# A hybrid GLA and sliding-window decoder layer on 8 cores: gate sums over whole blocks in the state pass, and a last phase of three column groups by rows

## The chip, the cores and the metric

The kernel runs on the 8 cores of one Trainium2 chip, one program on all of them with other inputs. Cores 2b and 2b+1 hold the first and the second 2048 tokens of batch element b. There is no exchange between cores: every core that holds a second half computes the state of the first half for itself, and the others do the same work on zeros. The metric is the device time of the slowest core in microseconds (us), as the median of several executions.

## The reference, cut to what matters

```python
proj = x @ w_in          # q_g k_g v_g g_g gk_lo | q_s k_s v_s, 4368 columns
gk = log_sigmoid(gk_lo @ w_gk2 + b_gk) / 16
# GLA, 4 heads, dk 128, dv 256: state' = exp(sum gk) * state + sum k_dec v^T
#   k_dec(t) = k(t) * exp(sum of gk behind t); o = q.state + causal part
# sliding window 128, 16 query heads, 2 kv heads, a learned sink for each head
mix = concat(gla_out, swa_out) @ w_out
x = layer_norm(ALPHA * x + mix)
hdn = square(relu(x @ w_up))       # 2048 -> 8192
x = layer_norm(ALPHA * x + hdn @ w_down)
```

A state of dk x dv is all that the GLA of the second half needs from the first half, and the last 128 tokens' k_s and v_s are all that the window needs.

## The kernel before, in words

Everything is recorded into one list of operations for each engine (PE, ACT, DVE, POOL, SP), in program order. `Prog.add` finds the waits from which pieces of a buffer an operation reads and writes, so each engine runs strictly in the order in which the operations were recorded. DMAs of weights and of transposed x are issued by POOL (they cast float32 to bf16 on the way), those of x rows, constants and y by SP. Each DMA names a stream, and a DMA waits for the one before it on its stream: a POOL DMA that waits holds all that stand behind it in POOL's order.

**Weights.** `WR` (the ring, 16384 columns) takes four weight pieces of 4096 columns. `load_w` and `release_w` call `issue_w`, which issues the next loads of the plan as soon as their place in the ring is free, never more than `wcap` in all. `XR[0]` and `XR[1]` hold transposed x, the hidden layer or the mixed heads in turn.

**State pass, `prev_state`.** 2048 earlier tokens in 4 blocks of 512, the last tokens first (`blocks`). For each block: `x_rows` transposes x on PE (two halves of 32 transposes each) and ACT and DVE copy it out; `gates` makes gk_lo; `decays` makes exp and ln of it for each of 4 heads on ACT, and DVE runs a scan for each head with the pattern `pat_f`, which is 0 at each 128th column so that the sum starts anew for each chunk of 128; then the chunk sums are scaled into `negcC` (L451) and added up from behind with one tiny addition for each chunk (L453 to L455). `keys` computes k for 4 heads (16 matmuls each), makes exp(c/16 + negcC) with four ACT instructions of 128 columns for each head (L472 to L474), multiplies on DVE into `kd_tmp` (L475), and `rows` transposes that on PE one head later. `sums` forms x^T k_dec, 16 groups of 4 matmuls, added up in `m_part`. In the order of PE, `sums(b, 0..7)`, `x_rows(b+1, 0)`, `gates(b+1)`, `sums(b, 8..15)`, `decays(b+1)`, `x_rows(b+1, 1)`, `keys(b+1)` follow one another. For block 0, k_s and v_s of the last 128 tokens are computed between the heads' keys and the first sums (L496 to L504), with weights in `wkv_prev` (in EX, where half of `m_part` goes afterwards). At the end the sums times the V weights give the state.

**Own tokens, `do_pass`,** twice for 1024 tokens: projections and both mixers, the output projection, the first LayerNorm, then the MLP in 4 slices `s` of 2048 hidden columns. In a slice, 32 units of 16 matmuls go up into `hdn`, reading `mixT`, and 32 units of 16 matmuls go down, for q (512 of the output's columns) and t (128 tokens), each followed by an addition into `acc[t]` on DVE (and bn_stats in the last slice). In the last slice of the last pass (`rows`), q 0 and q 1 run over all t; then for each t the units of q 2 and q 3 run one after the other, followed by `ln2`: bn_aggr, two instructions of 2048 columns on DVE (`centre`, `rescale`) and the DMA of y.

## Time and profile before

| | |
|---|---|
| time, median of 3 executions | 2823.77 us (2822.16 to 3043.3) |
| the profiled execution's own time | 2822.92 us |
| its span (slowest core, first to last instruction) | 2821.4 us |
| spans of the cores | 2810.8 to 2821.4 us |
| PE busy | 2726.7 us, 97% |
| DVE busy | 1013.9 us, 36% |
| ACT busy | 630.1 us, 22% |
| DMA | 256.24 MB moved, mean 91 GB/s |

The profiled execution's time is 1.5 us over its span, and 0.85 us under the median. "Busy" of PE counts matmuls whose ends are modelled. A line number in a row is often that of a helper: L292 is any matmul, L295 any transpose, L312 any activation, L315 a DVE tensor_tensor, L323 a scalar_tensor_tensor, L335 any DMA. Buffers tell more: `xreg` is XR, `wring` WR, `racc` RA, `rext` EX, `rexu` EY, `ps` a PSUM bank. `[1.44 <-DVE rexu L315]` behind a row means that the engine stood idle for 1.44 us before it, until that work was done.

### The profile page before, as it was taken

The page shows a single profiled execution, that of the slowest core. Times are in us where ns is not written, and L with a number is a line of the kernel's source. Part 1 is how long each engine was busy: PE and PEld are TensorE (multiplying, and loading weights), DVE is VectorE, ACT ScalarE, POOL GpSimd, SP SyncE. Part 2 cuts the span into 40 slices and gives each one's busy share as a digit, 9 for nine tenths or more (in the row PEclk, how much of TensorE's full clock was granted, in tenths as well). Part 3 has the DMA queues.
Part 4 walks back from the last instruction along what each step waited for, and adds up shares of the span by engine and source line. Part 5 has one row for each costly group of instructions (what it writes and reads, how often), then busy time and mean ns, then how long its engine had stood idle before and what let it go on. Part 6 is the DMA issues. An engine that isn't in the chain of part 4 may idle for free.

```text
span 2821.4 us, 37826 instructions; the slowest of 8 cores (2810.8 to 2821.4 us)
## 1 busy us (share of the span) xinstructions
PE 2726.7 (97%) x14367; PEld 1363.0 (48%) x14608; DVE 1013.9 (36%) x1480; ACT 630.1 (22%) x1347; POOL 125.1 (4%) x227
## 2 busy tenths in 40 slices
PE   6999999999999999999999999999999999999987
PEld 3446674444444444444444676444444444444433
DVE  2553545751211212121257444582211211221138
ACT  3434655331001001001003555332101101100100
POOL 2000000000000000000000000000000000000000
PEclk9999999999999999999999999999999999999998
DMA  9674445635454354445578334734354344335342
GB/s 153 84 122 75 78 89 99 144 78 92 69 88 75 60 90 75 75 69 89 83 121 194 75 63 104 159 81 90 60 90 77 73 74 91 75 60 90 75 75 120
DMA packets 50913, 256.24 MB, mean 91 GB/s; under 512 B 4656, under 2 KB 21552, under 8 KB 22192
## 3 DMA queue, kind: packets, MB, share of 16 engines
q0 software_dynamic: 44400, 211.47, 45.1%
q1 hardware_dynamic: 6336, 42.35, 4.2%
q8 instruction: 120, 1.97, 0.3%
q14 instruction: 57, 0.47, 0.1%
HBM read 448.47 MB, written 16.78 MB: 165 GB/s over the span
## 4 chain that ended last, share of the span: by engine, by line
PE 90%; DVE 4%; issue 2%; ACT 2%; DMA 2%; POOL 0%; DVEq 0%; ACTq 0%; POOLq 0%; SPq 0%
PE ps L292 88%; PE ps L295 1%; DVE racc L323 1%; ACT racc L312 1%; DVE racc L449 1%; DMA rexu<-w_kv 1%; DMA y<-racc 1%; DVE racc L315 0%; DMA wring<-w_down 0%; ACT rext L312 0%; ACT racc L327 0%; DVE rext L315 0%; DVE bnst L967 0%; ACT small L312 0%; DVE rexu L315 0%
## 5 line engine op out<-in xcount | busy, mean ns | idle before, releaser
L292 PE MATMUL ps<-wring,xreg 128*128 128x512 bf16 (+1 forms) x6594 | 1234.8, 346 | 12.2 <-DMA wring<-w_down 7.1
L292 PE MATMUL ps<-xreg,wring 128*128 128x512 bf16 (+1 forms) x5443 | 1200.8, 380 | 14.6 <-ACT racc L312 5.2
L292 PEld LDWEIGHTS ps<-wring,xreg 128*128 128x128 bf16 x6688 | 651.3, 98 | 583.0 <-issue 23.9
L292 PEld LDWEIGHTS ps<-xreg,wring 128*128 128x128 bf16 (+1 forms) x5568 | 539.5, 98 | 654.1 <-issue 21.0
L312 ACT ACTIVATE tmpr<-ps 128x512 f32<-128x512 f32 (+1 forms) x320 | 177.9, 556 | 1407.2 <-PE ps L292 1404.6
L315 DVE TENSOR_TENSOR xreg<-tmpr 128x512 bf16<-128x512 f32 x256 | 177.1, 692 | 705.0 <-ACT tmpr L312 705.0
L315 DVE TENSOR_TENSOR racc<-racc,ps 128x512 f32<-128x512 f32 x240 | 164.8, 687 | 507.9 <-PE ps L292 455.9
L323 DVE SCALAR_TENSOR_TENSOR racc<-racc,ps 128x512 f32<-128x512 f32 x128 | 87.8, 686 | 221.9 <-PE ps L292 221.6
L323 DVE SCALAR_TENSOR_TENSOR racc<-racc,small,rext 128x2048 f32<-128x2048 f32 x64 | 149.5, 2338 | 4.4 <-DVE racc L323 2.0
L292 PE MATMUL ps<-xreg 128*128 128x512 bf16 (+1 forms) x532 | 114.5, 373 | 0.6
L312 ACT ACTIVATE small<-small 128x1 f32<-128x1 f32 x192 | 38.7, 202 | 321.2 <-DVE small L826 312.4
L312 ACT ACTIVATE racc<-racc 128x512 f32<-128x512 f32 x128 | 80.0, 628 | 9.4 <-ACT racc L312 0.7
L292 PEld LDWEIGHTS ps<-xreg 128*128 128x128 bf16 x544 | 52.9, 98 | 60.4 <-issue 0.8
L335 POOL DMA_DIRECT2D wring<-w_up x64 | 33.8, 528 | 990.5 <-PE ps L292 988.1
L292 PE MATMUL ps<-racc 128*128 128x512 bf16 (+2 forms) x345 | 69.0, 339 | 3.4 <-DVE racc L329 2.2
L312 ACT ACTIVATE rext<-ps 128x512 bf16<-128x512 f32 x128 | 65.7, 604 | 26.1 <-PE ps L292 26.1
L335 POOL DMA_DIRECT2D wring<-w_down x64 | 33.9, 529 | 846.9 <-PE ps L292 846.9
L312 ACT ACTIVATE rext<-rext 128x512 f32<-128x512 f32 x64 | 40.3, 630 | 78.5 <-DVE rext L315 75.6
L315 DVE TENSOR_TENSOR rext<-rext,masks_b 128x512 bf16<-128x512 bf16 x128 | 52.1, 423 | 10.0 <-ACT rext L312 5.5
L323 DVE SCALAR_TENSOR_TENSOR rexu<-ps,small,racc 128x256 bf16<-128x256 f32 x64 | 31.0, 484 | 64.9 <-ACT small L312 64.9
L295 PE MATMUL ps<-ident_b,rexu 128*128 128x128 bf16 x448 | 41.0, 220 | 11.3 <-DVE rexu L315 8.5
L292 PEld LDWEIGHTS ps<-racc 128*128 128x128 bf16 x352 | 31.9, 98 | 35.2 <-issue 4.4
(94 smaller groups left out, 934.0 us busy)
## 6 DMA issues: line engine op xcount, KB each, us to landing
wring<-w_up POOLq DMA_DIRECT2D x64, 1024.0 KB, 10.1
wring<-w_down POOLq DMA_DIRECT2D x64, 1024.0 KB, 10.0
wring<-w_gla POOLq DMA_DIRECT2D x26, 1024.0 KB, 9.4
racc<-x_own SPq DMA_DIRECT2D x16, 1024.0 KB, 12.6
y<-racc SPq DMA_DIRECT2D x16, 1024.0 KB, 4.2
xreg<-xT_prev POOLq DMA_DIRECT2D x16, 512.0 KB, 32.1
xreg<-xT_own POOLq DMA_DIRECT2D x16, 512.0 KB, 16.2
wring<-w_qs POOLq DMA_DIRECT2D x8, 1024.0 KB, 10.8
```

What stands on the lines that cost most here:

```text
L292: P.add("pe", lambda h: h.matmul(out, lhsT=lhsT, rhs=rhs, start=start, stop=stop), [lhsT, rhs], [out])
L295: P.add("pe", lambda h: h.transpose(out, in_, ident_b[:]), [in_, ident_b[:]], [out])
L312: P.add("act", lambda h: h.activation(out, in_, func, **kw), rd, wr)
L315: P.add("dve", lambda h: h.tensor_tensor(out, in0, in1, op), [in0, in1], [out])
L323: P.add("dve", lambda h: h.scalar_tensor_tensor(out, in0, scalar, in1, op0, op1), rd, [out])
L335: P.add(q, lambda h: h.dma_start(out=out, in_=in_), reads, writes, stream=stream)
L449: hh.tensor_tensor_scan(o, d0, d1, 0.0, ALU.mult, ALU.add), [pat_f[:, :], tf],
```

## The change

In the state pass:

- The scan runs on over the whole block of 512: `pat_f` is set to ones by a DVE memset at the start, and the pattern with the zeros is loaded by SP after the last block (the own passes need it). `negcC` has one column for each block, made by one scaling and, from the second block on, one addition. The exp in `keys` is one ACT instruction of 512 columns for each head.
- In block 0 all eight copies of `x_rows` are on DVE.
- The k_s and v_s projections of the last 128 tokens come after block 1's keys. Their weights lie in XR[0], in the place of the last x block (rows of 256 columns), and are loaded behind the x of block 1. The x of the last block, the masks and the first V weights are issued after these projections, and so are the next two pieces of the ring.

In the own passes:

- `issue_x(3)` for `issue_x(2)` in the down loops (it acts only in the last slice of the first pass, where 8 pieces of x are queued).
- In the last slice of the last pass q 0 alone runs over all t. The weights of q 1 and q 2 (four pieces) are loaded by POOL into the other x region, which `mixT` held until the last unit up; those of q 3 come by the ring. Then for each t the units of q 1, 2 and 3 run, followed by `ln2_last`. For the last t it works in two halves of 1024 columns, each half with a DMA of its own.

```diff
-        wkv_prev = EX[:, 0:4096].rearrange("p (k n) -> p k n", n=256)
+        wkv_prev = XV[0][:, :, 512:768]
...
-            dma("sp", "c3", pat_f[:], scanpat, [], [pat_f[:]])
+            memset(pat_f[:], 1.0)
...
                 wks = [load_w(w_gla[h * 3][:, 0:2048], 16, 128) for h in range(4)]
+                queue_half(xT_prev, 1, 0, 1, 0)
+                issue_x(4)
                 load_piece("c8", wkv_prev, w_kv[:, 0:4096])
-                queue_half(xT_prev, 1, 0, 1, 0)
                 queue_half(xT_prev, 0, 1, 0, 0)
-                queue_half(xT_prev, 0, 0, 0, 1)
-                issue_x(12)
-                dma("pool", "c6", masks_b[:].rearrange("p a b -> p (a b)"), masks, [], [masks_b[:]])
-                wcap[0] = 6
+                issue_x(4)
...
-                        cp("act" if tq % 2 else "dve", x_tok[:, tq, kg2 * 1024:(kg2 + 1) * 1024], bkb)
+                        cp("act" if tq % 2 and b else "dve", x_tok[:, tq, kg2 * 1024:(kg2 + 1) * 1024], bkb)
...
-                    ts(negcC[:, :, s0:s0 + 4], c_f.rearrange("p h (c t) -> p h c t", t=128)[:, :, s0:s0 + 4, 127],
-                       -1.0 / 16.0, None, ALU.mult, ALU.bypass)
-                    for j in range(s0 + 3, s0 - 1, -1):
-                        if b > 0 or j < 7:
-                            tt(negcC[:, :, j], negcC[:, :, j], negcC[:, :, (j + 1) % 8], ALU.add)
+                    ts(negcC[:, :, b], c_f[:, :, s0 * 128 + 511], -1.0 / 16.0, None, ALU.mult, ALU.bypass)
+                    if b:
+                        tt(negcC[:, :, b], negcC[:, :, b], negcC[:, :, b - 1], ALU.add)
...
-                        for j in range(4):
-                            act(tf[:, j * 128:(j + 1) * 128], c_f[:, h, (s0 + j) * 128:(s0 + j + 1) * 128], AF.Exp,
-                                bias=negcC[:, h, s0 + j:s0 + j + 1], scale=1.0 / 16.0)
+                        act(tf, c_f[:, h, s0 * 128:s0 * 128 + 512], AF.Exp, bias=negcC[:, h, b:b + 1], scale=1.0 / 16.0)
...
                     if b == 0:
+                        bk = next_bank()
+                        for kc in range(16):
+                            mm(bk[:, 0:128], wkv_prev[:, kc, 0:128], blocks[0][:, kc, 384:512], kc == 0, kc == 15)
+                        ks_copies(bk, 0, 128)
+                        bk = next_bank()
+                        for kc in range(16):
+                            mm(bk[:, 0:128], blocks[0][:, kc, 384:512], wkv_prev[:, kc, 128:256], kc == 0, kc == 15)
+                        cp("act", vs[:, 0, :], bk[:, 0:128])
+                        queue_half(xT_prev, 0, 0, 0, 1)
+                        issue_x(4)
+                        dma("pool", "c6", masks_b[:].rearrange("p a b -> p (a b)"), masks, [], [masks_b[:]])
                         for h in range(2):
                             load_piece(f"wo{h}", wv_prev[h], w_gla[h * 3 + 1])
+                        wcap[0] = 6
+                        if wplan is not None:
+                            issue_w()
...
+                dma("sp", "c3", pat_f[:], scanpat, [], [pat_f[:]])
...
+                def ln2_last(t):
+                    mu, rs = stats(t)
+                    rows = slice(tok0 + t * 128, tok0 + (t + 1) * 128)
+                    cuts = [slice(0, D)] if t < 7 else [slice(0, 1024), slice(1024, D)]
+                    for c in cuts:
+                        stt(acc[t][:, c], acc[t][:, c], mu, gbc[:, c], ALU.subtract, ALU.mult)
+                    for i, c in enumerate(cuts):
+                        stt(acc[t][:, c], acc[t][:, c], rs, bbc[:, c], ALU.mult, ALU.add)
+                        dma("sp", f"z{t}" if i else f"y{t}", y[rows, c], acc[t][:, c], [acc[t][:, c]], [])
...
-                    for q in range(2 if rows else 4):
+                    early = [[], []]
+                    if rows:
+                        for i in range(4):
+                            wv = XR[(p + 1) % 2][:, i * 4096:(i + 1) * 4096].rearrange("p (k n) -> p k n", n=512)
+                            load_piece(f"wo{i}", wv, w_down[s * 8 + 2 + i])
+                            early[i // 2].append((None, wv))
+                    for q in range(1 if rows else 4):
                         wd = down_w(q)
-                        issue_x(2)
+                        issue_x(3)
...
-                        wds = [down_w(q) for q in (2, 3)]
+                        wds = early + [down_w(3)]
                         for t in range(8):
-                            for i in range(2):
-                                down_unit(2 + i, t, wds[i])
-                            drive(ln2(t))
+                            for i in range(3):
+                                down_unit(1 + i, t, wds[i])
+                            ln2_last(t)
```

## Rows read from the trace of the kernel before

**Rows 1.** Spans and granted clocks of two cores, from the list of all cores

```profile
core 0: 2821.4 us, clock 0.991
core 5: 2810.8 us, clock 0.996
```

**Rows 2.** What PE waited for, whole span: total us, times, longest us

```profile
PE ps L295 <- DVE rexu L315: 8.5, 5, 3.2
```

**Rows 3.** Timeline, block 0: start us, us, engine, line, operation, count, idle before

```profile
22.88 2.12 PE L292 MATMUL ps<-xreg,rexu 128*32 128x512 bf16 x16 [4.38 <-DMA rexu<-w_kv]
...
28.61 1.01 ACT L327 COPY racc<-ps 128x1024 bf16<-128x1024 bf16 x1 [0.69 <-PE ps L295]
...
29.52 0.69 ACT L312 ACTIVATE racc<-ps,negb 128x512 f32<-128x512 f32 x1
```

**Rows 4.** Timeline, block 0: scans, chunk sums, first exps, and PE behind them

```profile
31.04 5.12 DVE L449 TENSOR_TENSOR_SCAN racc<-pat_f,racc 128x512 f32<-128x512 f32 x4 [2.57 <-ACT racc L312]
...
36.55 0.71 DVE L315 TENSOR_TENSOR negcC<-negcC 128x4 f32<-128x4 f32 x3
37.35 2.44 ACT L312 ACTIVATE racc<-racc,negcC 128x128 f32<-128x128 f32 x8 [2.52 <-DVE negcC L315]
...
39.57 0.58 PE L295 MATMUL ps<-ident_b,rexu 128*128 128x128 bf16 x4 [3.21 <-DVE rexu L315]
...
39.95 4.47 PE L292 MATMUL ps<-xreg,wring 128*128 128x512 bf16 x10
...
46.41 3.62 PE L292 MATMUL ps<-xreg,wring 128*128 128x512 bf16 x16
```

**Rows 5.** Timeline, block 1: the same chain, and the sums behind it

```profile
77.08 0.98 DVE L315 TENSOR_TENSOR negcC<-negcC 128x4 f32<-128x4 f32 x4
77.99 1.29 DVE L329 COPY racc<-ps 128x1024 bf16<-128x1024 bf16 x2
...
79.53 0.69 DVE L315 TENSOR_TENSOR rexu<-ps,racc 128x512 bf16<-128x512 f32 x1 [0.25 <-ACT racc L312]
80.48 0.38 PE L295 MATMUL ps<-ident_b,rexu 128*128 128x128 bf16 x4 [1.44 <-DVE rexu L315]
...
90.25 7.07 PE L292 MATMUL ps<-racc 128*128 128x512 bf16 x31 [0.75 <-DVE racc L329]
```

**Rows 6.** Timeline, POOL: the issue that waited for block 1's last x piece

```profile
56.23 0.74 POOL L335 DMA_DIRECT2D xreg<-xT_prev  x1 [2.71 <-DMA xreg<-xT_prev]
```

**Rows 7.** Timeline, last slice down: PE and the ring's loads

```profile
2679.92 58.87 PE L292 MATMUL ps<-wring,xreg 128*128 128x512 bf16 x266
2680.75 0.53 POOL L335 DMA_DIRECT2D wring<-w_down  x1 [13.41 <-PE ps L292]
...
2744.56 3.57 PE L292 MATMUL ps<-wring,xreg 128*128 128x512 bf16 x8 [5.77 <-DMA wring<-w_down]
...
2749.44 51.66 PE L292 MATMUL ps<-wring,xreg 128*128 128x512 bf16 x228 [1.30 <-DMA wring<-w_down]
```

**Rows 8.** DMA view, 2675 to 2760 us in 40 slices of 2.125 us: written GB/s

```profile
GB/s 0 0 0 54 181 197 66 8 0 0 0 0 0 0 0 19 181 173 131 154 220 116 0 0 0 0 0 0 15 170 158 158 162 227 96 0 8 0 0 0
```

**Rows 9.** Timeline, the last two tiles on DVE, and the last DMA

```profile
2800.72 0.68 DVE L315 TENSOR_TENSOR racc<-racc,ps 128x512 f32<-128x512 f32 x1
...
2802.12 0.67 DVE L315 TENSOR_TENSOR racc<-racc,ps 128x512 f32<-128x512 f32 x1
...
2804.05 2.35 DVE L323 SCALAR_TENSOR_TENSOR racc<-racc,small,rext 128x2048 f32<-128x2048 f32 x1
...
2808.84 0.68 DVE L315 TENSOR_TENSOR racc<-racc,ps 128x512 f32<-128x512 f32 x1
...
2817.18 0.33 SPq L335 DMA_DIRECT2D y<-racc  x1
```

**Rows 10.** DMA view, start: two issues of SP and POOL, KB each, us to landing

```profile
pat_f<-scanpat SPq DMA_DIRECT2D x1, 256.0 KB, 3.3
rexu<-w_kv POOLq DMA_DIRECT2D x1, 128.0 KB, 17.1
```

More of the change, by code:

```diff
@@ L258, in build_program @@
         x1b = [EY[:, i * 2048:(i + 1) * 2048] for i in range(2)]
+        XV = [XR[i][:, :].rearrange("p (k t) -> p k t", k=16) for i in range(2)]
         x_tok = RA[:, 12288:20480].rearrange("p (t e) -> p t e", e=2048)
@@ L268, in build_program @@
         bbc = f32v(EX, 4096, 2048)
-        XV = [XR[i][:, :].rearrange("p (k t) -> p k t", k=16) for i in range(2)]
         acc = [f32v(RA, t * 4096, 2048) for t in range(8)]
@@ L495, in prev_state @@
                 rows = keys(0)
-                bk = next_bank()
-                for kc in range(16):
-                    mm(bk[:, 0:128], wkv_prev[:, kc, 0:128], blocks[0][:, kc, 384:512], kc == 0, kc == 15)
-                ks_copies(bk, 0, 128)
                 rows(3)
-                bk = next_bank()
-                for kc in range(16):
-                    mm(bk[:, 0:128], blocks[0][:, kc, 384:512], wkv_prev[:, kc, 128:256], kc == 0, kc == 15)
-                cp("act", vs[:, 0, :], bk[:, 0:128])
                 for b in range(4):
@@ L986, in do_pass @@
                     if rows:
-                        wds = [down_w(q) for q in (2, 3)]
+                        wds = early + [down_w(3)]
                         for t in range(8):
-                            for i in range(2):
-                                down_unit(2 + i, t, wds[i])
-                            drive(ln2(t))
-                        for wd in wds:
-                            release_w(wd[0][0])
-                            release_w(wd[1][0])
+                            for i in range(3):
+                                down_unit(1 + i, t, wds[i])
+                            ln2_last(t)
+                        for wi, _ in wds[2]:
+                            release_w(wi)
                 late.extend(lns)
@@ L1000, in record @@
                 do_pass(p)
-            P.add("sp", lambda h: h.nop(), [T("stream", f"y{t}") for t in range(8)], [])
+            P.add("sp", lambda h: h.nop(), [T("stream", f"{c}{t}") for c in "yz" for t in range(8)], [])
             return wlog
```

## The prediction

> **What bounds the kernel now.** I read the engines' busy time and the granted clock first (table above): PE is busy for 97% of the span, so time can only come from where PE stands still or runs slowly, and from what follows its last matmul. The list of PE's waits then says where it stands still. In the state pass it waits 8.5 us in all for DVE's `kd_tmp` [rows 2], besides the first loads, and the timelines show these waits one by one [rows 3 to 5]. At the end it waits for the ring's weights [rows 7], and after its last matmul at 2749.44 + 51.66 = 2801.1 us the span goes on for 20.3 us, which is DVE working off a backlog and the last DMA of y [rows 9]. In between (some 2500 us) the change touches only the issue of eight x pieces. The two ends, without the wait for the very first loads, are all there is to gain: at most some 45 us, 1.6%.
>
> **The end of the kernel.** *The ring's stall goes.* In the last slice, q 3's weights can be issued only when q 1 has left the ring, so PE waits 5.77 and 1.30 us for them and then runs its matmuls at half the clock (8 in 3.57 us, 446 ns each) [rows 7]. Undisturbed, the 272 matmuls of 17 units take 58.87 us (266 of them have records), 0.216 us each, a unit 3.46 us [rows 7]. The 512 matmuls of the slice take 110.8 us and would end at 2679.92 + 110.8 = 2790.7 us, not 2801.1: 10.4 us.
>
> *Five loads at once take its place.* The POOL queue now holds the ring's last piece (q 3) and then the four pieces for q 1 and q 2, all of which wait for the last unit up, so they are issued from 2680.75 us on. A single piece takes about 10 us, and a pair 15 us (seven slices of 2.125 us) [rows 8]. A further piece of 1.05 MB adds 5 us by the pair, and 6.1 us by the mean of the pair's five full slices, 172 GB/s. The third of the five (q 1's second) lands after 20 to 22 us, at 2703 us at the latest, and is needed after q 0's eight units, at 2707.6 us. The fifth lands after 30 to 34.4 us, at 2710.8 to 2715.2 us, and is needed halfway into q 2's first unit, at 2707.6 + 3.46 + 1.73 = 2712.8 us. So a stall of 0 to 2.4 us comes back; I take 1.2 us, the middle. A wait of 1.44 us in block 1 left the clock alone (the matmuls behind it ran at 0.22 us) [rows 5], so no clock is charged for it.
>
> The Trainium skill (DMA: Bandwidth & Descriptors, "Queues, rings and completion order") says that descriptors of one ring are taken in ring order, but that a later one may finish its write before an earlier one. By order alone the sum stands; by overtaking, q 1's pieces would be late, which is the third rival below.
>
> *The backlog on DVE goes.* With two units a row, one tile costs DVE 2808.84 - 2800.72 = 8.12 us, while PE needs 2 x 3.46 = 6.9 us for it, so DVE falls behind and PE's end is not the end. A unit costs DVE 2802.12 - 2800.72 = 1.40 us [rows 9]. With three units a tile costs 9.52 us against PE's 10.4 us: DVE keeps up, and only the last tile's work is left after PE's end. That is 0.1 us to the addition, 1.93 us from it to `centre` (2804.05 - 2802.12), four halves of 1024 columns at half of 2.35 us with small gaps, 5.1 us, 0.1 us to the issue, and the DMA. A DMA of 1 MB takes 2821.4 - 2817.18 = 4.2 us [rows 9], one of 256 KB from the same queue 3.3 us [rows 10]; between them I take 3.7 us for 512 KB. Sum 10.9 us, where it was 20.3 us. The two halves themselves bring little: whole, the same part is 2 x 2.35 + 0.2 + 4.2 = 9.1 us against 8.8 us.
>
> New end by these terms: 2790.7 + 1.2 + 10.9 = 2802.8 us, 18.6 us earlier.
>
> **The state pass, block 0.** *Start of the gates:* they wait for their weights, which landed 17.1 us after the issue behind 2 MB of x [rows 3, 10]. The 256 KB of `pat_f` leave the start. They landed within 3.3 us, mostly before the x data came, so the gain is between 0 and 256 KB at 172 GB/s, 1.5 us; I take 0.5. The memset lies in time in which DVE has nothing to do. *Copies:* ACT's copy ran until 29.62 us and held the first exp [rows 3]; with it on DVE, the exp starts when its matmul is done, some 0.55 us earlier. DVE has four copies more, of half the length of those on ACT, before its first scan. *Chunk sums:* the three additions go (36.55 to 37.35 us): 0.8 us. *Exp:* four instructions of 0.305 us lie before the first product; one of 512 columns costs what the exp in rows 3 does, 0.69 us: 0.6 us less [rows 3, 4]. The chain to `kd_tmp` is 0.5 + 0.55 + 0.8 + 0.6 = 2.45 us shorter, and PE, which waited 3.21 us, resumes 2.45 us earlier after a wait of 1.2 us. *Clock:* behind the 3.21 us, ten matmuls took 4.47 us, and the 16 of that head 6.4 us until 46.41, where 16 take 3.62 us later [rows 4]. With a wait of 1.2 us, less than the 1.44 us that cost no clock [rows 5], the clock should stay: 2.7 us.
>
> *k_s and v_s moved.* They filled PE while the last `kd_tmp` was made, and take 2.3 us (32 matmuls). At the old place PE now has the waits that blocks 1 to 3 show (0.9 us, then 0.75 us before the sums); at the new one they fill the 0.75 us [rows 5]. I charge 0.9 us net. Their copies there (three on ACT, two on DVE) lie beside PE work. Queued behind them on POOL are the last block's x, the masks, two V weights and two ring pieces, 6.4 MB, which used to be issued at the start or two blocks later. At 172 GB/s they take 37 us; x, first in the order, is there 16 us after the issue and needed about 37 us after it. The two ring pieces leave the crowd at block 3. The weights of k_s and v_s land later than before but are needed some 30 us later.
>
> Block 1's x, on the other hand, now stands ahead of 1 MB of these weights: its last piece landed at 56.2 us [rows 6] and comes some 6 us earlier, at 50 us; the new PE order asks for it at about 53 us. So the loads don't eat the gain, with 3 us to spare. The rows written for k_s and v_s are 512 B now; the Trainium skill (DMA: Bandwidth & Descriptors, "Specifications") sets the limit for full rate at just 512 B, and no row here shows such a load.
>
> **Blocks 1 to 3.** Four additions (0.98 us) become one, and the first product waits on DVE then, not on ACT: it comes behind two copies of 1.29 us. These start 0.7 us earlier, at 77.3 us, and end at 78.6 us, where the product started at 79.53 us [rows 5]. PE's wait of 1.44 us shrinks by 0.9 us, and so in the two blocks after it (1.3 us each): 2.6 us.
>
> State pass: -2.45 - 2.7 + 0.9 - 2.6 = -6.9 us. With the end, -25.5 us: the profiled execution's 2822.9 becomes 2797.4, and with the 0.85 us by which the median lies over it, **2798 us**. The longer reach of `issue_x` I cost at nothing: the pieces are needed 80 us later, behind full PE work; without that cover a piece of 512 KB would cost some 3 us.
>
> **Rivals.**
> *No slow clock anywhere.* Core 5 has a clock of 0.996 and a span of 2810.8 us [rows 1]. If after the change the slowest core is one like it, some 20 us off that (the sum without the clock's 2.7 us and part of the stall's 3 us) gives 2791 us of span, 2792 as a time. For it: the waits behind which core 0 slowed are shortened. Against: the first loads' waits stay. Chance 0.15.
> *The state pass gives little:* the clock falls behind the shorter wait too, or block 1's x lands late by what PE gained. Then 4 to 6 us of the 6.9 are gone: 2803. Chance 0.13.
> *q 1's weights are late:* the five loads share the bandwidth and land together, at about 2714 us. PE then waits 6.7 us at 2707.6 and loses some 3 us of clock as in rows 7: 8.5 us more than in the sum, 2806. Chance 0.15.
> *Slower than before:* the same five loads run at well under the rate of rows 8, because all eight cores ask for 10 MB of HBM reads in the same moment. 5.24 MB must land within 32 us for no stall; the gain of 25 us is eaten when they need 58 us, below some 95 GB/s, and at 80 GB/s (66 us) the time would be 2831. Against it: the lowest full slice in rows 8 is 131 GB/s. Chance 0.02.
>
> **How the numbers follow.** The forecast itself has 0.55, with a range of its own of 2793 to 2803 (the bounds: stall 0 to 2.4, gates 0 to 1.5, the last DMA 3.3 to 4.2, and 2 us for the cores' spread). Over all cases the range is 2789 to 2808. About 2% (56 us) is what a measurement of this kernel can tell from no change; no case but a broken one gets there: faster 0.01, same 0.97, slower 0.02.
>
> **What the profile of the changed kernel would show.** PE's list of waits without `w_down` over 2.4 us, and the last matmul within 12 us of the end; DVE idle between tiles in the last 80 us; the wait for `kd_tmp` in block 0 near 1.2 us with matmuls of 0.22 us behind it, and near 0.5 us in blocks 1 to 3. I am wrong if PE's wait for q 1 or q 2 is over 3 us, if a wait for x appears in block 1 or 3, or if the middle 2500 us change.

## The result, and the profile after

The changed kernel takes 2798.76 us (median of four executions, 2797.45 to 2802.79). Against the kernel before the ratio is 0.9917, 95% interval 0.9893 to 0.9941: 0.8% faster, some 24 us. (Many executions, of the kernel before above all, were disturbed, up to 3372 us, and the ratios and all that follows leave these out.) The kernel before takes 2822 to 2827 us, and once 2846. The profiled executions are 2822.92 and 2798.56 us, 24.4 us apart, and so are their spans.

Where the 24.4 us went is best read from four stretches, for each core: up to the first matmul of the own tokens, from there to the first unit down of the last slice, from there to PE's last matmul, and the tail behind it. This table is worked out from the cores' timelines:

```
us                     own tokens start   middle            last slice   tail   span
before, core 0               186.5        2493.4               121.2     20.3   2821.4
after,  core 0               178.3        2496.6               112.1     10.1   2797.0
before, mean of 8            184.9        2492.0 (2489-2494)   119.5     20.2   2816.7
after,  mean of 8            177.5        2491.5 (2487-2497)   112.5     10.2   2791.6
```

The two ends gain 7.4 and 17.0 us on the mean of the cores, and the middle 0.5, within its scatter. The slowest core is not the same one in each execution: the cores' spans lie 10.6 us apart before and 12.3 us after, as the list of cores has it.

```profile
core 0: 2797.0 us, clock 0.996
core 1: 2785.2 us, clock 0.999
...
core 3: 2796.0 us, clock 0.998
...
core 5: 2784.7 us, clock 0.998
...
core 7: 2796.5 us, clock 0.997
```

**Block 0 of the state pass,** timeline of core 0 (it answers to rows 3 and 4: start, duration, engine, operation, count, idle before):

```profile
23.60 2.12 PE L292 MATMUL ps<-xreg,rexu 128*32 128x512 bf16 x16 [4.54 <-DMA rexu<-w_kv]
...
25.80 1.28 ACT L327 ACT_TABLE_LOAD   x1 [25.80 <-PE ps L292]
...
27.10 0.58 ACT L327 CAST rexu<-ps 128x512 bf16<-128x512 f32 x1
...
29.20 0.69 ACT L312 ACTIVATE racc<-ps,negb 128x512 f32<-128x512 f32 x1 [1.51 <-PE ps L292]
...
30.71 5.11 DVE L447 TENSOR_TENSOR_SCAN racc<-pat_f,racc 128x512 f32<-128x512 f32 x4 [0.93 <-ACT racc L312]
...
35.93 0.17 DVE L319 TENSOR_SCALAR negcC<-racc 128x4 f32<-128x4 f32 x1
36.19 1.33 ACT L312 ACTIVATE racc<-racc,negcC 128x512 f32<-128x512 f32 x2 [1.70 <-DVE negcC L319]
37.02 1.30 DVE L315 TENSOR_TENSOR rexu<-ps,racc 128x512 bf16<-128x512 f32 x2 [0.92 <-ACT racc L312]
37.85 0.38 PE L295 MATMUL ps<-ident_b,rexu 128*128 128x128 bf16 x4 [1.25 <-DVE rexu L315]
38.07 3.62 PE L292 MATMUL ps<-xreg,wring 128*128 128x512 bf16 x16
```

PE waits 1.25 us for `kd_tmp`, not 3.21, and the 16 matmuls behind it take 3.62 us, at the full 2.4 GHz. From the gates' first matmul to this point it is 14.25 us, where it was 39.57 - 22.88 = 16.69 us [rows 3, 4]. The table load of ACT, which stood in front of the first copies before, now stands in front of the gates' copy, beside 32 transposes, and delays nothing: the copy is done at 27.68 us and PE asks for it at 28.67.

**Block 1,** the same chain (rows 5):

```profile
71.78 0.17 DVE L319 TENSOR_SCALAR negcC<-racc 128x4 f32<-128x4 f32 x1
72.06 0.17 DVE L315 TENSOR_TENSOR negcC<-negcC 128x4 f32<-128x4 f32 x1
72.16 1.29 DVE L329 COPY racc<-ps 128x1024 bf16<-128x1024 bf16 x2
...
73.36 1.52 DVE L315 TENSOR_TENSOR rexu<-ps,racc 128x512 bf16<-128x512 f32 x2
74.30 0.38 PE L295 MATMUL ps<-ident_b,rexu 128*128 128x128 bf16 x4 [0.29 <-DVE rexu L315]
...
83.16 1.95 PE L292 MATMUL ps<-xreg 128*128 128x128 bf16 x32
...
84.94 7.07 PE L292 MATMUL ps<-racc 128*128 128x512 bf16 x32
```

The wait of 1.44 us is 0.29 us, and in blocks 2 and 3, where it was 1.29, it is 0.13 us at most. The moved projections (83.16) take the place of the 0.75 us before the sums.

**The last slice down and the tail,** core 0 (rows 7 and 9). The first fence is POOL and PE; the second begins with the last addition and shows what is left behind the last matmul:

```profile
2674.86 27.79 PE L292 MATMUL ps<-wring,xreg 128*128 128x512 bf16 x128
...
2675.70 0.53 POOL L335 DMA_DIRECT2D wring<-w_down  x1 [13.41 <-PE ps L292]
...
2676.26 2.16 POOL L335 DMA_DIRECT2D xreg<-w_down  x4
...
2702.49 5.34 PE L292 MATMUL ps<-xreg 128*128 128x512 bf16 x24
...
2709.04 1.89 PE L292 MATMUL ps<-xreg 128*128 128x512 bf16 x8 [1.21 <-DMA xreg<-w_down]
...
2710.77 3.62 PE L292 MATMUL ps<-wring,xreg 128*128 128x512 bf16 x16
```

```profile
2787.01 0.69 DVE L315 TENSOR_TENSOR racc<-racc,ps 128x512 f32<-128x512 f32 x1 [0.75 <-PE ps L292]
...
2788.97 4.87 DVE L323 SCALAR_TENSOR_TENSOR racc<-racc,small,rext 128x1024 f32<-128x1024 f32 x4
...
2792.78 1.53 SPq L335 DMA_DIRECT2D y<-racc  x2
```

The five loads are there, and PE waits 1.21 us once, halfway into q 2's first unit (24 matmuls from `xreg` have run: 16 of q 1 and 8 of q 2). DVE waits 0.75 us for PE before the last addition, so it has no backlog. The tail is 10.1 us.

### The profile page after: what moved, and what is told of

Its sections match the earlier page's. It is cut to its first block, busy times and chain, and to the rows that moved or that the text cites. A ratio compares the mean times of both kernels' runs of the same rounds, so it can differ in the third digit from the quotient of the medians.

```text
span 2797.0 us, 38012 instructions; the slowest of 8 cores (2784.7 to 2797.0 us)
## 1 busy us (share of the span) xinstructions
PE 2736.8 (98%) x14608; PEld 1361.5 (49%) x14608; DVE 1014.7 (36%) x1475; ACT 617.2 (22%) x1295; POOL 125.7 (4%) x227
## 4 chain that ended last, share of the span: by engine, by line
PE 93%; DMA 2%; DVE 2%; ACT 2%; issue 1%; POOL 0%; DVEq 0%; ACTq 0%; POOLq 0%; SPq 0%
PE ps L292 91%; PE ps L295 2%; DMA xreg<-w_down 1%; ACT racc L312 1%; DMA rexu<-w_kv 1%; DVE racc L323 1%; DMA y<-racc 1%; ACT rext L312 0%; DVE racc L447 0%; DVE rext L315 0%; POOL xreg L335 0%; DVE racc L315 0%; ACT small L312 0%; ACT rexu L312 0%; DVE racc L329 0%
## 5 line engine op out<-in xcount | busy, mean ns | idle before, releaser
L292 PE MATMUL ps<-wring,xreg 128*128 128x512 bf16 (+1 forms) x6432 | 1182.7, 345 | 0.3 <-DVE racc L323 0.3
L292 PEld LDWEIGHTS ps<-wring,xreg 128*128 128x128 bf16 x6432 | 625.7, 98 | 543.3 <-issue 12.2
L292 PEld LDWEIGHTS ps<-xreg,wring 128*128 128x128 bf16 (+1 forms) x5568 | 539.2, 98 | 654.0 <-issue 20.3
L292 PE MATMUL ps<-xreg 128*128 128x512 bf16 (+2 forms) x832 | 174.2, 369 | 1.2 <-DMA xreg<-w_down 1.2
L323 DVE SCALAR_TENSOR_TENSOR racc<-racc,small,rext 128x2048 f32<-128x2048 f32 (+1 forms) x66 | 149.7, 2273 | 4.6 <-DVE racc L323 2.2
L292 PEld LDWEIGHTS ps<-xreg 128*128 128x128 bf16 x832 | 79.7, 98 | 92.1 <-issue 2.5
## 6 DMA issues: line engine op xcount, KB each, us to landing
xreg<-xT_own POOLq DMA_DIRECT2D x16, 512.0 KB, 17.8
```

Source lines behind the costliest of these rows:

```text
L292: P.add("pe", lambda h: h.matmul(out, lhsT=lhsT, rhs=rhs, start=start, stop=stop), [lhsT, rhs], [out])
L323: P.add("dve", lambda h: h.scalar_tensor_tensor(out, in0, scalar, in1, op0, op1), rd, [out])
```

## The experiments

All of them were compared with the kernel before, on one chip for each group: e_start, e_end, e_two and e_order in the first, e_sums, e_moves, e_whole and e_late in the second, e_lean and e_late2 in the third. The changed kernel itself was not timed in the second and third groups; the kernel before was in all three, with medians of 2825.2, 2823.9 and 2824.5 us, so times of different groups are comparable to some 1.3 us. The means of the stretches, worked out as above, stand here for all:

```
us, mean of 8 cores   own start  middle            last slice  tail   time of a run
before                  184.9    2492.0              119.5     20.2   2822 to 2827
after                   177.5    2491.5 (2487-2497)  112.5     10.2   2798.8
e_start                 178.0    2491.3              118.6     19.8   2815.6
e_end                   185.2    2491.6              111.6     10.2   2808.8
e_two                   177.8    2492.9              110.7     18.8   2806.5
e_order                 177.7    2493.6 (2487-2497)  110.7     10.2   2798.8
e_sums                  177.4    2491.7              118.5     20.0   2816.8
e_moves                 184.1    2492.8              119.4     20.0   2824.6
e_whole                 177.4    2490.9              112.3     11.7   2800.6
e_late                  176.9    2490.6 (2490-2492)  110.7     10.3   2791.2
e_late2                 177.3    2490.8 (2490-2492)  110.7     10.5   2792.2
e_lean                  177.3    2489.7 (2488-2491)  110.7     10.2   2792.0
```

The last column is the median time. For e_late it rests on two executions alone, and the same kernel was therefore timed again as e_late2.

### Each end by itself: e_start and e_end

e_start takes `prev_state` and what stands ahead of it from the changed kernel and `do_pass` from the one before; e_end the other way round. (`issue_x(3)` thus belongs to e_end.) Of each edit against the changed kernel one line is shown:

```diff
-                    for q in range(1 if rows else 4):
+                    for q in range(2 if rows else 4):
...
```

```diff
-            memset(pat_f[:], 1.0)
+            dma("sp", "c3", pat_f[:], scanpat, [], [pat_f[:]])
...
```

> The state pass of the change with the end of the kernel before. My theory (the two ends are worth what they are worth, one by one, and the middle 2490 us are the same on the mean of the cores): the own tokens start at 177.5 us on the mean of the cores, as in the changed kernel, against 184.9 before; time 2816, which is 7 to 8 under the kernel before. Rival (what the state pass gains is given back in the middle, where core 0 of the changed kernel lost 3.2 of its 8.3 us): the stretch from the own tokens' first matmul to the last slice down is over 2494 us on the mean of the cores, and the time is 2819 or more.

> The end of the change with the state pass of the kernel before. My theory: PE waits 0 to 4 us for the five loads and nowhere else in the last slice, the last matmul is 10 to 11 us before the end of the span, and the time is 2805 to 2807 (17 to 18 under the kernel before). Rival (the two parts share a gain, for example because a shorter start moves where the clock falls): e_start and e_end together give 3 us more or less than the whole change's 24.

Measured: e_start has a ratio of 0.9967 (0.9957 to 0.9978), 9 us under the kernel before; 2815.6 us were measured where 2816 were expected, and the own tokens start at 178.0 us on the mean. e_end has 0.9944 (0.9927 to 0.9961), 16 us; PE waits 0 to 2.3 us for the loads, and the tail is 10.2 us. Its time is 2 us over what I had expected, and I have no better reason for that than the cores' scatter. The two add up to 25 us, the whole change has 23 to 24: the parts don't share a gain. The middle is 2491.3 and 2491.6 us: the rival that the state pass's gain is given back there has fallen. Core 0's loss of 3.2 us in the middle was one draw from a scatter, 5 us wide in the profile of the kernel before and 10 us wide in those of the changed kernel and of e_start and e_end; what scatters is shown with e_late.

### Stall and backlog at the end: e_two

```diff
-                            load_piece(f"wo{i}", wv, w_down[s * 8 + 2 + i])
+                            load_piece(f"wo{i}", wv, w_down[s * 8 + 4 + i])
...
-                    for q in range(1 if rows else 4):
+                    for q in range(2 if rows else 4):
...
-                        wds = early + [down_w(3)]
+                        wds = early
...
-                            for i in range(3):
-                                down_unit(1 + i, t, wds[i])
+                            for i in range(2):
+                                down_unit(2 + i, t, wds[i])
```

> The whole change, but q 0 and q 1 run over all t from the ring, and the four early pieces in the dead x region are those of q 2 and q 3, which run row by row as before. This takes away the stall and keeps the backlog on DVE. My theory (10 us of the end are the stall, 8 us the backlog): no wait of PE for weights, not even 1.2 us, because the early pieces have 55 us; the tiles follow one another on DVE every 8.1 us, PE's last matmul is 17 to 19 us before the end; time 2805, 7 over the changed kernel. Rival (the stall was all there was, and DVE's backlog is short once PE isn't held up): within 3 us of the changed kernel's 2798.

Measured: 2806.5 us, 7.7 over the changed kernel; the last slice takes 110.67 us on every one of the eight cores, with no wait at all, and the tail is 18.8 us. The last tiles on DVE of this kernel (core 3, timeline):

```profile
2780.66 2.35 DVE L323 SCALAR_TENSOR_TENSOR racc<-racc,small,rext 128x2048 f32<-128x2048 f32 x1
...
2788.78 2.35 DVE L323 SCALAR_TENSOR_TENSOR racc<-racc,small,rext 128x2048 f32<-128x2048 f32 x1
...
2796.90 4.87 DVE L323 SCALAR_TENSOR_TENSOR racc<-racc,small,rext 128x1024 f32<-128x1024 f32 x4
```

A tile every 8.12 us, as in rows 9, and the last one's `centre` begins 10.7 us after PE's last matmul (2786.2 us). So the early weights by themselves are worth the stall (119.5 to 110.7 us, 8.8 us on the mean), and the third column group the backlog (18.8 to 10.2 us, 8.6 us). The 1.4 us from 20.2 to 18.8 us are the last tile's cut, which e_two has too. That was the expectation, and "the stall was all" has fallen.

### The order of the five loads: e_order

```diff
-                        release_w(wi)
+                        if s == 3 and pi == 1 and u == 7:
+                            last_up = wi
+                        else:
+                            release_w(wi)
...
                             early[i // 2].append((None, wv))
+                        release_w(last_up)
```

> The whole change with one thing turned round: POOL issues the four early pieces first and the ring's last piece (q 3) behind them. My theory (the wait of 0.2 to 3.6 us on the cores is the fifth load in one queue, 5 to 6 us for each piece ahead of it): no core waits for q 2 any more, since its second piece is the fourth and lands 5 to 6 us earlier, and q 3's has 2 us longer; the time is 1 to 3 us under the changed kernel, 2796. Rival (the five share the bandwidth and land together, in no order): the wait stays as it is or moves to q 1 or q 3, and the time too.

POOL's timeline in this kernel (core 0; the first unit down began at 2673.9 us):

```profile
2672.20 0.53 POOL L335 DMA_DIRECT2D xreg<-w_down  x1 [10.88 <-PE ps L292]
2672.95 0.53 POOL L335 DMA_DIRECT2D xreg<-w_down  x1 [0.22 <-issue]
2673.74 0.53 POOL L335 DMA_DIRECT2D xreg<-w_down  x1 [0.26 <-issue]
2674.72 0.53 POOL L335 DMA_DIRECT2D xreg<-w_down  x1 [0.46 <-issue]
2675.24 0.54 POOL L335 DMA_DIRECT2D wring<-w_down  x1
```

Measured: the last slice is 110.67 us on all eight cores, where the changed kernel had 111.0 to 116.3, with waits of 0 to 3.6 us. The DMA view of core 0 gives the times from issue to landing, for the changed kernel and for e_order (median of the four early pieces, and the ring's piece):

```profile
xreg<-w_down POOLq DMA_DIRECT2D x4, 1024.0 KB, 24.5
wring<-w_down POOLq DMA_DIRECT2D x1, 1024.0 KB, 9.7
```

```profile
xreg<-w_down POOLq DMA_DIRECT2D x4, 1024.0 KB, 18.6
wring<-w_down POOLq DMA_DIRECT2D x1, 1024.0 KB, 30.2
```

The ring's piece landed after 9.7 us where it stood first and after 30.2 us where it stood last. So the five were served in the order of their issue, and the rival of shared bandwidth has fallen. (The Trainium skill, DMA: Bandwidth & Descriptors, "Queues, rings and completion order", says in a paragraph on the queues of SP and ACT that descriptors are taken in ring order but that a later one may finish its write first. These loads are POOL's; the trace shows the order and no overtaking that would cost anything.) Turning the order did two things at once, which this run doesn't separate: the pieces that q 1 and q 2 need have one load less ahead of them, and they are issued 3.1 us earlier against the first unit down (1.7 us ahead of it, not 1.4 us behind), as POOL no longer waits in front of them for the ring's place. By the 6 us that each load ahead costs here (an estimate: 33 us for five, 9.7 for the first), the first alone covers a wait of 3.6 us, and the second 3.1 us of it. (The early pieces can start before the last unit up ends because each of them lies over a fourth of `mixT` only, and the last unit has read the first fourth by then; the issues lie 0.75 to 0.98 us apart, about the 0.86 us of four matmuls.) The time, though, is 2798.8 us, no less than the changed kernel's: 1.8 us less in the last slice were met by 2.1 us more in the middle, within its scatter. The stretch shows the gain, the time doesn't.

### Sums or moves: e_sums and e_moves

e_sums is the kernel before with the edits of the gate sums alone; e_moves is e_start with them undone, so that only copies, projections and loads are moved. The main lines (the scaling into one column for each block and the pattern's load after the last block go with them):

```diff
-                    for j in range(s0 + 3, s0 - 1, -1):
-                        if b > 0 or j < 7:
-                            tt(negcC[:, :, j], negcC[:, :, j], negcC[:, :, (j + 1) % 8], ALU.add)
+                    if b:
+                        tt(negcC[:, :, b], negcC[:, :, b], negcC[:, :, b - 1], ALU.add)
...
-                        for j in range(4):
-                            act(tf[:, j * 128:(j + 1) * 128], c_f[:, h, (s0 + j) * 128:(s0 + j + 1) * 128], AF.Exp,
-                                bias=negcC[:, h, s0 + j:s0 + j + 1], scale=1.0 / 16.0)
+                        act(tf, c_f[:, h, s0 * 128:s0 * 128 + 512], AF.Exp, bias=negcC[:, h, b:b + 1], scale=1.0 / 16.0)
...
-            dma("sp", "c3", pat_f[:], scanpat, [], [pat_f[:]])
+            memset(pat_f[:], 1.0)
```

> The kernel before with the gate sums over whole blocks alone: the pattern of ones, one negcC column for each block, one exp for each head; no copy, load or projection is moved. My theory (the chain is what PE waited for): PE's wait for kd_tmp in block 0 falls from 3.2 to 1.8 us, in blocks 1 to 3 from 1.3 or 1.4 us to under 0.4 us each, and the own tokens start 5.0 us earlier on the mean of the cores (1.4 + 3 x 1.1 + the slow clock's share), at 179.9 us; time about 5 us under the kernel before. Rival (the moves are what counts, since with block 1's x behind the k_s and v_s weights PE meets the loads): the own tokens start at 182 us or later, with a wait for x in block 1.

> The state pass of the change with the gate sums in chunks as before (four exps for each head, three or four additions, the pattern loaded at the start), with the end of the kernel before: only the copies in block 0, the k_s and v_s projections and the loads are moved. My theory: the own tokens start 1.5 to 2.5 us earlier than before on the mean of the cores (0.55 by the copies, 0.6 at the old place, and less than the 0.9 charged at the new one), at 182.5 to 183.4 us; PE waits 2.7 us in block 0 and 1.3 in the others. The two halves together give the 7.4 us of the whole. Rival (the parts need each other: the earlier chain only pays because block 1's x comes earlier): the moves alone give nothing and e_sums gives less than 4.

Measured: e_sums starts the own tokens at 177.4 us, as early as the whole change; e_moves at 184.1 us, 0.8 before the kernel before, where 1.5 to 2.5 had been expected, with a ratio of 0.999 (0.9967 to 1.0013). The gate sums by themselves give the whole gain of the state pass, 7.5 us where I had expected 5.0, and on top of them the moves are worth nothing. The state pass in steps, mean of the cores, worked out from the timelines:

```
us                                          before  e_sums  e_moves  after
gates' first matmul                          23.64   22.49   23.11   22.63
to the first transposes of kd_tmp            16.11   14.83   15.54   14.34
to the second (16 matmuls between)            4.96    3.70    4.42    3.67
to the first sums                             6.50    6.51    6.50    6.09
block 1 (sums 0 to sums 1)                   37.55   36.40   38.54   37.40
block 2                                      37.82   36.30   37.35   36.19
block 3                                      37.45   36.30   37.74   36.29
```

The moves save 0.5 us before the first transposes and 0.4 us before the first sums, and pay 1.0 us in block 1 for the projections put there. PE in block 0 of e_sums and of e_moves (core 2 each):

```profile
38.32 0.38 PE L295 MATMUL ps<-ident_b,rexu 128*128 128x128 bf16 x4 [1.90 <-DVE rexu L315]
38.55 3.61 PE L292 MATMUL ps<-xreg,wring 128*128 128x512 bf16 x16
```

```profile
39.91 0.58 PE L295 MATMUL ps<-ident_b,rexu 128*128 128x128 bf16 x4 [2.63 <-DVE rexu L315]
40.29 4.98 PE L292 MATMUL ps<-xreg,wring 128*128 128x512 bf16 x16
```

Behind the wait of 1.9 us 16 matmuls take 3.61 us, as on all eight cores of e_sums; behind the one of 2.6 us they take 4.98 us on this core, and 4.9 to 5.0 on four of the eight of e_moves.

### The last tile in one piece: e_whole

```diff
-                    cuts = [slice(0, D)] if t < 7 else [slice(0, 1024), slice(1024, D)]
+                    cuts = [slice(0, D)]
```

> The whole change, with the last tile not cut in two: centre and rescale over 2048 columns and one DMA of 1 MB for t 7. My theory (the halves bring little): from the last matmul to the end 10.4 to 11.2 us, where the changed kernel has 10.2; the time is within 1 us of it. Rival (the cut is what shortened the tail, as the last DMA took 3.2 us and not the 3.7 in my sum): 11.5 us or more.

Measured: a tail of 11.7 us on every core against 10.2 with the cut, and 2800.6 us, about 2 us over the changed kernel. The rival's tail came, and the cut is worth 1.5 us, not the 0.3 of my sum. The two instructions end at 2794.4 us here and the span 4.7 us later; with the cut the second DMA lands 3.2 us after the last half is done.

### The wait in the middle: e_late, and once more as e_late2

On top of e_order's edit:

```diff
-                                if t % 3:
-                                    late_step()
+                                late_step()
```

> The kernel with the turned order of loads, and with a second change: in the first pass's last slice a step of the second LayerNorm is put behind every unit of q 3, not two of three. In the changed kernel PE stands still for 5.4 us at the start of the second pass, since ACT's exp waits for y's DMA of tile 2, whose place it overwrites. My theory (DVE had 1 to 2 us idle behind each unit, so the steps can come earlier at no cost): the wait falls to under 2 us, the middle stretch to 2487 to 2489 us on the mean of the cores, the time to 2791 or 2792. Rival (DVE falls behind PE in these units, 4.0 us against 3.5, and PE pays at the banks what it gains): the wait moves into the slice and the time stays at 2796 to 2798.

> The same kernel as e_late once more, timed in more rounds beside e_lean. Theory (the wait of 5.4 us for y's DMA is what made the cores' middle stretch scatter over 10 us): the cores' spans lie within 4 us of one another again and the middle stretch at 2490 to 2491 us on the mean; time 2791, 0.988 of the kernel before. Rival (the narrow spread was chance): spans over 8 us apart, time 2795 or more.

Here is what ACT waits for at the start of the second pass, in the changed kernel (core 0) and PE behind it:

```profile
ACT racc L312 <- DMA y<-racc: 6.1, 1, 6.1
```

```profile
1499.74 0.69 ACT L312 ACTIVATE racc<-ps,negb 128x512 f32<-128x512 f32 x1 [6.10 <-DMA y<-racc]
...
1500.57 9.62 PE L292 MATMUL ps<-xreg,wring 128*128 128x512 bf16 x31 [5.39 <-ACT racc L312]
```

The first exp of the second pass writes `tmpf`, which lies in the place of tile 2 of the first pass, and that tile's y DMA has to be out. The 32 matmuls behind the wait take 9.62 us where 7.07 is full speed: a wait of 5.4 us and 2.5 us of half clock. This wait differs most between the cores: 2.5 to 5.8 us in the kernel before, 0 to 5.4 us in the changed one, 0 to 5.6 in e_order. It is not the only thing that does: at two places of the attention part, near 450 us in the first pass and near 1750 us in the second, up to 13 or 14 matmuls run at half the clock on some cores and at full clock on others, up to some 3 us each. In the kernel before that is so near 450 us on all eight cores and near 1750 us on none, in the changed one on two and on five. In e_late2:

```profile
core 0: 2789.7 us, clock 0.996
core 3: 2790.3 us, clock 0.995
core 4: 2787.6 us, clock 0.998
core 7: 2788.7 us, clock 0.997
```

It is 0.8 to 1.2 us on every core of e_late and e_late2, the spans lie within 2.7 us of one another in both, and the time is 2791.2 and 2792.2 us, with a ratio of 0.9885 (0.9868 to 0.9902) in the second: some 7 us under the times of the changed kernel and of e_order. (The changed kernel's ratio has the interval 0.9893 to 0.9941, so the ratios alone would not quite separate the two; the times, 2790.9 to 2792.7 us against 2794.6 to 2802.8, do not overlap.) What I expected of the middle's mean (2487 to 2489 us) was not there: it is 2490.6 and 2490.8. The best cores of the changed kernel (1 and 5, with waits of 2.1 us and none) were at 2487 and lose 3 us; the worst, at 2497, gains 6. Since the slowest core is the time, a narrower scatter is worth more than a better mean. The mean stays because of the clock: near 1745 us all eight cores of e_late and of e_late2 have the half-clock stretch, and core 1 of the changed kernel had none, with the same 18 us of PE's waits in the whole middle (2487.3 us there, 2490.4 on core 1 of e_late). Why it falls on all eight was not tried. The rival's price for earlier steps is small: PE's waits in the middle sum to 17.8 us on most cores, where the cores that had drawn no wait had some 16.

### Without the moves: e_lean

e_lean is e_late with the state pass of e_sums.

> The state pass of e_sums (whole-block gate sums alone, none of the moves) with the end of the change, the turned order of loads and the LayerNorm step behind every unit. My theory (the moves of copies, projections and loads add nothing to the gate sums: both start the own tokens at 177.4 us): the own tokens start within 0.7 us of e_late2's, and the time is within 1.5 us of it, 2791 to 2793. Rival (the moves are worth 1 to 2 us that scatter hid, since the wait in block 0 is 1.9 us here and 1.26 with them): 2 us or more over e_late2.

Measured: 2792.0 us, ratio 0.9885 (0.9865 to 0.9904), the same as e_late2; the own tokens start at 177.3 us in both. The version that beats both kernels needs none of the moves in the state pass.

## Why the time came as predicted, and which step of the prediction failed

2798 us was forecast, with 2789 to 2808 as the range, and 2798.8 measured. The mechanism of the two ends is borne out, but the prediction failed in a step, by its own signs: it called itself wrong if the middle 2500 us changed, and it wanted PE's list of waits without `w_down` over 2.4 us.

**The step that failed** is the middle put at nothing ("in between the change touches only the issue of eight x pieces"), with the path of core 0 in one profile priced as the path of the kernel. What the runs show in its place: the middle of each core is a draw, 2489 to 2494 us in the profile before and 2487 to 2497 in the one after, made of a wait of 0 to 6 us for y's DMA (6.5 at most, in e_two) and of stretches at half the clock, and it was 3.2 us longer on core 0. e_late took the draw of the wait away, and the time fell by 7 us. The waits for `w_down` were 2.56 us on core 7 and 0.61 and 2.97 us on core 3, 3.6 us for q 2, where over 3 us was a sign of being wrong too.

That the sum still met the time is luck in part. On core 0 it was forecast as 6.9 (state pass), 9.2 (last slice), 9.4 (tail) and 0 (middle), 25.5 us in all. Measured were 8.3, 9.1 and 10.2 us, less the 3.2 us lost in the middle: 24.4 us. The terms of the sum, one by one:

- **The ring's stall.** Forecast 10.4 us for core 0, with the slow clock behind it. Measured, without any wait, 110.67 us (e_two, e_order) where core 0 had 121.2: 10.5 us. Right; on the mean of the cores it is 8.8.
- **The five loads.** Forecast a wait of 1.2 us, between 0 and 2.4, halfway into q 2's first unit. Measured 1.21 us on core 0, at just that matmul, and 0 to 3.6 us over the cores, mean 1.4. Place and size are right, the bound was too narrow: core 3 waited 0.6 and 3.0 us and then lost some 2 us more by the clock. e_order shows that the loads are served in the order of issue and that turning it takes the wait away.
- **The backlog on DVE.** Forecast a tail of 10.9 for 20.3 us; measured 10.2. The mechanism is shown by e_two. The mis-sized term is the last tile's cut: priced at 0.3 us, worth 1.5 (e_whole). The four halves took 4.87 us, not 5.1, and the end came 3.2 us after them, not 3.8; whole, the same part took 9.6 us, not 9.1.
- **Start of the gates.** Forecast 0.5 us; the gates start at 23.5 us on the mean of the three kernels that load the pattern at the start and whose stages were read (before, e_end, e_moves), and at 22.6 us in the eight that don't. Right in kind, 0.9 us in size, and 0.4 to 1.0 within one group; on core 0 of the two profiles it is hidden by scatter (22.88 and 23.60).
- **Chain in block 0.** Forecast 1.95 us behind the gates' start, and a wait of 1.2 us; measured 1.8 us on the mean, 2.4 on core 0, and a wait of 1.25 us.
- **Clock in block 0.** Forecast 2.7 us. Right for core 0 (6.6 to 3.7 us for the stretch). But on the mean it is 1.3 us, as four of the eight cores had no slow clock there before. I had priced the slowest core of one profile and taken it for the kernel. The reason given, that a wait shorter than 1.44 us costs no clock, held in block 0 and is no rule: the trace of before has, near 454 us, waits of 1.00 and 1.36 us with slow matmuls behind them (last section).
- **k_s and v_s moved.** Forecast a loss of 0.9 us, measured 0.6 (0.4 gained, 1.0 lost). Right in size. What failed is a reading behind it: I gave weight to block 1's x coming 6 us earlier. It was not needed: e_sums, with the loads in the old order, has no wait for x either.
- **Blocks 1 to 3.** Forecast 0.9 us each, 2.6 in all. Measured in e_sums, where nothing is moved: 1.15, 1.5 and 1.15 us, 3.8 in all. The term that was off is the wait that I left standing: 0.5 us a block, where 0.29 us are left in block 1 and 0.13 in the others. In block 2 PE's wait for the last head's `kd_tmp` fell too, from 1.26 to 0.90 us.
- **The middle.** Forecast unchanged; 0.5 us shorter on the mean, 3.2 us longer on core 0. The trace of before showed the wait at the start of the second pass, 5.2 us on core 0 and 2.5 on others, and I had left it out since the change doesn't touch it. The mean hides two shifts: the half-clock stretch near 450 us went from eight cores to two, the one near 1750 us came on five.

Two numbers of the working were off without weight: four exps of 0.305 us against one of 0.69 save 0.5 us, not 0.6, and the gain would be eaten when 5.24 MB need 58 us, which is 90 GB/s, not 95.

Of the rivals, "no slow clock anywhere" did not come (clocks of 0.996 to 0.999, with slow stretches in the middle still there on seven of the eight cores); "the state pass gives little" and "q 1's weights are late" fell with the stretches; nothing was slower.

What stays open: why the y DMA of tile 2 is out up to 5 us later on some cores than on others was not tried, and neither was how the slow clock near 450 and 1745 us in e_late could be removed.

## What to carry to other kernels

Work out what one row of tiles costs the engine behind PE, and what it costs PE: if the first is more, end the kernel with more matmul units for each row rather than with a faster epilogue, and put their weights where a buffer has just died. Several loads that come free at one moment land in the order of their issue, about 6 us for each MB here (the fifth was there 33 us after the first issue, the first of them 9.7 us after it), so issue them in the order of need. And look at all cores before pricing a wait: where a wait differs from core to core, the slowest core's time is its worst draw, and taking away one cause of the scatter was worth 7 us here, about as much as all the work on the state pass.

## What the hardware showed that I had not expected

The clock behind a wait of PE's in block 0: after a wait of 3.0 to 3.3 us (before and e_end, 16 cores), 9 cores ran the next head at half clock, for up to 6.4 us; after 2.6 us (e_moves) 4 of 8, for 5.0 us; after 1.6 to 1.9 us (e_sums and e_lean) and after 1.2 to 1.3 us (the changed kernel, e_start, e_order, e_whole, e_late and e_late2) none of 64.

That is no rule of the wait's length, though. Here is core 0 near 450 us, first in the kernel before, then in the changed one:

```profile
450.90 0.27 PE L292 MATMUL ps<-S_b,racc 128*128 128x256 bf16 x1 [1.00 <-ACT small L312]
...
453.86 0.59 PE L292 MATMUL ps<-racc,ksT 64*128 64x512 bf16 x2 [1.36 <-DVE rexu L323]
454.38 5.31 PE L292 MATMUL ps<-xreg,wring 128*128 128x512 bf16 x16
```

```profile
443.31 0.27 PE L292 MATMUL ps<-S_b,racc 128*128 128x256 bf16 x1 [1.00 <-ACT small L312]
...
446.27 0.59 PE L292 MATMUL ps<-racc,ksT 64*128 64x512 bf16 x2 [1.36 <-DVE rexu L323]
446.79 3.63 PE L292 MATMUL ps<-xreg,wring 128*128 128x512 bf16 x16
```

The same matmuls behind the same two waits, 1.00 and 1.36 us, took 5.31 us in one and 3.63 us in the other. What decides it these runs don't show.

Two DMAs of 512 KB, issued 1.2 us apart, were out 3.2 us after the last half's data was ready; one of 1 MB needed 4.7 us from there. I had taken 3.7 us from issue to landing for 512 KB, between 4.2 us for 1 MB and 3.3 us for the load of 256 KB [rows 10]; from the second issue it was 3.0 us. The load may be a poor measure of a store: it goes the other way, and other loads were issued beside it at the start.

The table load of ACT, the only one of the execution, took 1.28 us, and the copy behind it began 0.02 us after its end. The Trainium skill (ScalarE: Activation LUTs, "What ACT_TABLE_LOAD costs") adds a drain of about 1.38 us to each switch; this load shows none, but ACT had run nothing before it, so a switch between two sets is not what it shows.
